# Unread matrix products in gaps of TensorE, and one operation for the next thresholds of the token choice

**Profiler page.** One profiled execution on the slowest core, in us unless ns is written; L12 is line 12 of the kernel. 1 busy time (PEld: TensorE's weight loads), 2 busy tenths in 40 slices (PEclk: granted clock), 3 DMA queues, 4 the chain that ended last, 5 costly groups with the idle time before them and its releaser, 6 DMA issues.

```text
span 2548.4 us, 39439 instructions; the slowest of 8 cores (2531.2 to 2548.4 us)
## 1 busy us (share of the span) xinstructions
PE 2195.9 (86%) x12059; PEld 1777.1 (70%) x12059; DVE 1364.5 (54%) x2508; ACT 905.9 (36%) x1565; POOL 487.4 (19%) x784
## 2 busy tenths in 40 slices
PE   5999999898886999994788899888889988888882
PEld 4755554477775888784677778777777777777772
DVE  5567777838885443465224344443444434444477
ACT  5478778847765444332011111111111111111124
POOL 0000000004551010001122222222222222222255
PEclk9999999999987999995699999999999999999996
DMA  8110001011102241116899999999999999999995
GB/s 239 30 25 13 13 17 38 1 40 34 34 26 95 80 130 55 50 75 205 270 331 336 335 334 332 333 333 334 332 331 334 334 332 331 331 330 335 334 320 193
DMA packets 105842, 508.06 MB, mean 199 GB/s; under 512 B 15573, under 2 KB 16618, under 8 KB 71274
## 3 DMA queue, kind: packets, MB, share of 16 engines
q0 software_dynamic: 90432, 461.78, 57.5%
q1 hardware_dynamic: 15210, 43.76, 5.5%
HBM read 484.51 MB, written 26.21 MB: 200 GB/s over the span
## 4 chain that ended last, share of the span: by engine, by line
PE 58%; DMA 18%; DVE 11%; issue 7%; ACT 4%; POOL 1%; DVEq 1%; ACTq 0%; PEld 0%; PEldq 0%; SPq 0%; POOLq 0%
DMA SR<-w_gate_up 14%; PE psum L1774 12%; PE psum L1801 6%; PE psum L512 6%; PE psum L392 6%; PE psum L1199 5%; PE psum L499 4%; DVE acc L1921 3%; PE psum L1787 3%; PE psum L1743 3%; PE psum L483 2%; PE psum L238 2%; DMA RB<-w_gate_up 1%; PE psum L1759 1%; PE psum L847 1%
## 5 line engine op out<-in xcount | busy, mean ns | idle before, releaser
L1774 PE MATMUL psum<-RB,SR 128*128 128x256 f32 x3264 | 455.2, 295 | 54.0 <-DMA SR<-w_gate_up 52.6
L1774 PEld LDWEIGHTS psum<-RB,SR 128*128 128x128 f32 x3264 | 431.1, 201 | 86.7 <-issue 79.9
L1905 DVE TENSOR_TENSOR RB<-sgt,psum 128x256 fp32r<-128x256 f32 x256 | 107.6, 420 | 626.6 <-ACT sgt L1844 616.2
L1844 ACT ACTIVATE sgt<-psum 128x256 f32<-128x256 f32 x256 | 98.3, 384 | 882.9 <-PE psum L1774 882.8
L1921 DVE TENSOR_TENSOR acc<-acc,psum 128x512 f32<-128x512 f32 x480 | 307.0, 680 | 1.4 <-PE psum L1801 1.1
L599 ACT ACTIVATE SR<-psum 128x1024 fp32r<-128x1024 f32 x256 | 257.1, 1027 | 68.9 <-PE psum L499 61.3
L1801 PE MATMUL psum<-RB 128*128 128x512 f32 x960 | 268.6, 401 | 9.4 <-DVE RB L1912 8.7
L1712 POOL DMA_DIRECT2D SR<-w_down x204 | 108.9, 534 | 725.8 <-PE psum L1787 702.2
L1787 PE MATMUL psum<-SR,RB 128*128 128x512 f32 x816 | 223.0, 395 | 20.4 <-DVE RB L1905 20.4
L392 PE MATMUL psum<-RA,SR 128*128 128x512 f32 x896 | 229.5, 405 | 3.5 <-DVEq L150 1.8
L637 DVE TENSOR_TENSOR zacc<-zacc,SR 128x1024 f32<-128x1024 f32 x160 | 195.9, 1224 | 28.7 <-ACT SR L599 18.3
(11 more groups left out here) (311 smaller groups left out, 3277.9 us busy)
## 6 DMA issues: line engine op xcount, KB each, us to landing
SR<-w_gate_up POOLq DMA_DIRECT2D x204, 1024.0 KB, 17.7
SR<-w_down POOLq DMA_DIRECT2D x204, 512.0 KB, 15.1
RB<-w_gate_up POOLq DMA_DIRECT2D x52, 1024.0 KB, 17.8
RB<-w_down POOLq DMA_DIRECT2D x52, 512.0 KB, 15.3
x<-x SPq DMA_DIRECT2D x16, 512.0 KB, 6.6
SR<-w_hg POOLq DMA_DIRECT2D x16, 512.0 KB, 4.2
kvw<-w_kv POOLq DMA_DIRECT2D x16, 512.0 KB, 4.0
h<-wos SPq DMA_DIRECT2D x16, 512.0 KB, 2.6
```

Of the source, the lines that this page charges most:

```text
L1774: ins = pe.matmul(ps[4 + f % 2][:, h * 256:(h + 1) * 256], wgu_b[i][:, h, j, :], xs3[ex % 2][:, j, :], start=j == 0, stop=j == 7)
```

**Starting point.**

| what | value |
|---|---|
| time, median of 3 runs | 2539.93 us (2535.13 to 2596.72) |
| span of the profiled execution, slowest core | 2548.4 us (cores 2531.2 to 2548.4) |
| mean granted TensorE clock of the cores | 0.933 to 0.940 |
| TensorE busy | 2195.9 us (86%) |
| VectorE busy | 1364.5 us (54%) |
| ScalarE busy | 905.9 us (36%) |
| the chain that ended last | PE 58%, DMA 18%, DVE 11%, issue 7%, ACT 4% |

**Task.**

```python
# x (8, 2048, 1024), mem (8, 256, 1024); one layer; all float32
h = layer_norm(x, emb_ln_g, emb_ln_b)
u = einsum('bld,dc->blc', h, w_in)
hg_out = hgrn2_group(...)             # gated linear recurrence, 4 heads, both directions
da_out = diff_attention_group(...)    # differential attention, 4 heads
mix = einsum('blc,cd->bld', concatenate([hg_out, da_out], -1), w_mix_out)
h = layer_norm(alpha * h + mix, ln1_g, ln1_b)
h = layer_norm(alpha * h + memory_cross_attention(h, mem, wq, wk, wv, wo), ln2_g, ln2_b)
h = layer_norm(alpha * h + expert_choice_moe(h, w_router, w_gate, w_up, w_down), ln3_g, ln3_b)

def expert_choice_moe(h, w_router, w_gate, w_up, w_down):      # 16 experts, D_FF 2048
    cap = 2 * L // 16                                          # 256 tokens for each expert
    aff = softmax(einsum('bld,de->ble', h, w_router), axis=-1)
    gates, idx = top_k(swapaxes(aff, 1, 2), cap)
    xs = h[idx]
    a = silu(einsum('becd,edf->becf', xs, w_gate)) * einsum('becd,edf->becf', xs, w_up)
    y = einsum('becf,efd->becd', a, w_down) * gates[..., None]
    return scatter_add(idx, y)
```

**Change tried.** A new function of TensorE's stream, `keep_clock_pe(pe, bank, n)`, issues n products of 128x128 by 128x320 of constants into a bank of PSUM that nobody reads at that time. It is called ahead of mixing (75), in the output projection before the last two tiles (26), ahead of the affinities' transposes (14), in each of the 14 rounds (7), after the rounds (4), after the positions (26), and after the first expert's list (34). In a round the next thresholds are made from the number of hits and a base in one operation; the lower bound and the base are made while the counts are being added. The thresholds and their outcomes of all rounds are kept, and the last lower bound is the largest threshold that passed.

```diff
--- before.py
+++ after.py
@@ -158,6 +158,11 @@
             sp.dma_start(out=gB, in_=lng_d[k].partition_broadcast(128)).then_inc(s_lnp, 16)
             sp.dma_start(out=bB, in_=lnb_d[k].partition_broadcast(128)).then_inc(s_lnp, 16)
 
+        def keep_clock_pe(pe, bank, n):
+
+            for _ in range(n):
+                pe.matmul(ps[bank][:, 0:320], onesR, zsel_t[:, :], start=True, stop=True)
+
         mv, rstd, nmr = stt[:, 12:14], stt[:, 14:15], stt[:, 15:16]
         mean, var = stt[:, 12:13], stt[:, 13:14]
         st6 = stt[:, 0:12].rearrange("p (a b) -> p a b", b=6)
@@ -939,6 +944,8 @@
                         square_sum_hg_pe(pe, 5 * (k - NB + 1) + i + 1)
             for n in range(11, 16):
                 square_sum_hg_pe(pe, n)
+            pe.wait_ge(s_oa, 16)
+            keep_clock_pe(pe, 7, 75)
 
         def square_sum_hg_pe(pe, n):
             if n == 0:
@@ -1474,6 +1481,8 @@
                     if t >= 2:
                         pe.wait_ge(s_lnx, 32 + t - 1)
                     project_pe(pe, t, w_o, s_wom)
+                if t == 16:
+                    keep_clock_pe(pe, 7, 26)
                 if 2 <= t < 18:
                     pe.wait_ge(s_woy, 2 * (t - 1))
                     if t >= 3:
@@ -1537,8 +1546,11 @@
         mx, rs = Fb(2560, 16), Fb(2576, 16)
         mask, tri = rmask_t[:, 0:256], rmask_t[:, 256:384]
         affT, maskT, grp = Fb(3072, 256), Fb(3328, 256), Fb(3584, 128)
-        low, hits, cnt3, thr3, over3 = Fb(3712, 1), Fb(3713, 1), Fb(3716, 3), Fb(3720, 3), Fb(3728, 3)
-        step3, most3 = Fb(3732, 3), Fb(3736, 3)
+        low, hits, cnt3 = Fb(3712, 1), Fb(3713, 1), Fb(3716, 3)
+        tested, passed = Fb(3744, 3 * NITER), Fb(3792, 3 * NITER)
+        thr3 = [tested[:, 3 * i:3 * i + 3] for i in range(NITER)]
+        over3 = [passed[:, 3 * i:3 * i + 3] for i in range(NITER)]
+        step3, most3, base3 = Fb(3732, 3), Fb(3736, 3), Fb(3740, 3)
         signs, under = Fb(5248, 256), Fb(5504, 256)
         s_tri, s_acc = sem("tri_loaded"), sem("h2_back")
         s_rex, s_rv, s_bis, s_cnt = sem("router_exp"), sem("router_vector"), sem("bisect_vector"), sem("bisect_counts")
@@ -1571,15 +1583,18 @@
                 pool.wait_ge(s_h2s[i], 128)
 
         def rt_pe(pe):
+            keep_clock_pe(pe, 5, 14)
             pe.wait_ge(s_rv, 5)
             for h in range(2):
                 ins = pe.transpose(ps[3][:, 128 * h:128 * h + 128], aff[:, 128 * h:128 * h + 128], ident)
             ins.then_inc(s_aft, 1)
             pe.wait_ge(s_grp, 16)
             for it in range(NITER):
-                pe.wait_ge(s_bis, 5 * it + 4)
+                keep_clock_pe(pe, 5, 7)
+                pe.wait_ge(s_bis, 6 * it + 3)
                 pe.wait_ge(s_rex, it + 2)
                 pe.matmul(ps[it % 2][:, 0:3], grp, cnt3, start=True, stop=True).then_inc(s_cnt, 1)
+            keep_clock_pe(pe, 5, 4)
             pe.wait_ge(s_rv, 6)
             for h in range(2):
                 ins = pe.transpose(ps[3][:, 128 * h:128 * h + 128], maskT[:, 128 * h:128 * h + 128], ident)
@@ -1591,21 +1606,23 @@
             for d in range(1, 16):
                 ins = pe.matmul(ps[2][:, 16 * d:256], onesR, mask[:, 0:256 - 16 * d], start=False, stop=d == 15)
             ins.then_inc(s_pos, 1)
+            keep_clock_pe(pe, 5, 26)
 
         def rt_act(act):
             act.wait_ge(s_rv, 2)
             act.activation(aff, aff, AF.Exp).then_inc(s_rex, 1)
             act.wait_ge(s_afc, 1)
             for it in range(NITER):
-                act.wait_ge(s_bis, 5 * it + 2)
-                act.activation(signs, affT, AF.Sign, bias=thr3[:, 2:3], scale=-1.0, accum_out=cnt3[:, 2:3]).then_inc(s_rex, 1)
+                act.wait_ge(s_bis, 6 * it + 1)
+                act.activation(signs, affT, AF.Sign, bias=thr3[it][:, 2:3], scale=-1.0, accum_out=cnt3[:, 2:3]).then_inc(s_rex, 1)
 
         def rt_dve(dve):
             for i in range(3):
                 dve.memset(step3[:, i:i + 1], float(i + 1))
-                dve.memset(thr3[:, i:i + 1], (i + 1) / 4.0)
+                dve.memset(thr3[0][:, i:i + 1], (i + 1) / 4.0)
                 dve.memset(most3[:, i:i + 1], (T - CAP, T - CAP, T - 2 * CAP)[i])
-            dve.memset(low, 0.0).then_inc(s_bis, 2)
+            dve.memset(low, 0.0)
+            dve.memset(hits, 0.0).then_inc(s_bis, 1)
             lg = te(ps[6][:, 0:256])
             dve.wait_ge(s_lgt, 16)
             dve.tensor_reduce(mx, lg, axis=AX.X, op=ALU.max).then_inc(s_rv, 1)
@@ -1621,18 +1638,25 @@
             dve.tensor_copy(affT, ps[3][:, 0:256]).then_inc(s_afc, 1)
             dve.wait_ge(s_afc, 1)
             for it in range(NITER):
-                quarter, n = 4.0 ** -(it + 1), 5 * it
+                quarter, n = 4.0 ** -(it + 1), 6 * it
                 total = ps[it % 2][:, 0:3]
-                dve.wait_ge(s_bis, n + 2)
+                dve.wait_ge(s_bis, n + 1)
                 for i in range(2):
-                    dve.tensor_scalar((maskT, under)[i], affT, thr3[:, i:i + 1], 0.0, ALU.is_lt, ALU.add, accum_out=cnt3[:, i:i + 1]).then_inc(s_bis, 1)
+                    dve.tensor_scalar((maskT, under)[i], affT, thr3[it][:, i:i + 1], 0.0, ALU.is_lt, ALU.add, accum_out=cnt3[:, i:i + 1]).then_inc(s_bis, 1)
+                dve.scalar_tensor_tensor(low, hits, 4.0 * quarter, low, ALU.mult, ALU.add).then_inc(s_bis, 1)
+                dve.wait_ge(s_bis, n + 4)
+                dve.scalar_tensor_tensor(base3, step3, quarter / 4, low.broadcast_to([128, 3]), ALU.mult, ALU.add).then_inc(s_bis, 1)
 
                 dve.wait_ge(s_cnt, it + 1)
-                dve.scalar_tensor_tensor(over3, total, 1.0, most3, ALU.mult, ALU.is_le, accum_out=hits).then_inc(s_bis, 1)
-                dve.wait_ge(s_bis, n + 5)
-                dve.scalar_tensor_tensor(low, hits, quarter, low, ALU.mult, ALU.add).then_inc(s_bis, 1)
+                dve.scalar_tensor_tensor(over3[it], total, 1.0, most3, ALU.mult, ALU.is_le, accum_out=hits).then_inc(s_bis, 1)
                 dve.wait_ge(s_bis, n + 6)
-                dve.scalar_tensor_tensor(thr3, step3, quarter / 4, low.broadcast_to([128, 3]), ALU.mult, ALU.add).then_inc(s_bis, 1)
+                if it + 1 < NITER:
+                    dve.scalar_tensor_tensor(thr3[it + 1], hits.broadcast_to([128, 3]), quarter, base3, ALU.mult, ALU.add).then_inc(s_bis, 1)
+
+            dve.tensor_tensor(passed, passed, tested, ALU.mult).then_inc(s_bis, 1)
+            dve.wait_ge(s_bis, 6 * NITER + 1)
+            dve.tensor_reduce(low, passed, axis=AX.X, op=ALU.max).then_inc(s_bis, 1)
+            dve.wait_ge(s_bis, 6 * NITER + 2)
             dve.tensor_scalar(maskT, affT, low, None, ALU.is_ge).then_inc(s_rv, 1)
             dve.wait_ge(s_aft, 2)
             dve.tensor_copy(mask, ps[3][:, 0:256]).then_inc(s_rv, 1)
@@ -1803,6 +1827,7 @@
 
         def moe_pe(pe):
             list_pe(pe, 0)
+            keep_clock_pe(pe, 5, 34)
             pe.wait_ge(s_ixv, 3)
             for q in range(4):
                 xs_piece_pe(pe, 0, q)
```

**After the run.** The edit hardly moved the run time (-0.31%).

The changed kernel took 2528.47 us (median of 7 runs, 2525.5 to 2570.96), the kernel before 2538.0 us beside it. The ratio is 0.9969, 95% interval 0.9957 to 0.998: about 8 us faster, within 2%. Some runs of every kernel are some per cent longer, with a lower granted clock on some cores; ratios, intervals and mean spans leave these out.

What follows compares the result with a forecast made beforehand. A chain of small VectorE and TensorE steps, with TensorE at half clock, was taken as the bound. Its terms summed to near 20 us gained, less 1.5 for a dipping clock: 2521 us forecast, between 2509 and 2535.

Steps and rivals of the forecast that it cites:

- the start of mixing: Ahead of mixing, products on the chain halve if the clock holds: about 2.4 us of 4.8 gained.
- the output projection: Last transposes and logits give 1.0 and 3.4 us, less 0.6 for the products' overrun: about 4 us.
- the choice of tokens: Rounds 6 us, list 3.3, positions and transposes around the rounds some 2; the reflection counts 11.3 us.
- the first gather and gate_up: Behind the first list, the first gather's transposes and gate_up were to gain some 2 us.
- a clock that dips: Over the whole sum of gains, 1.5 us taken off in case the clock dips.
- TensorE at half clock set part of the pace of the choice: From the waits through the choice, a VectorE-TensorE chain sets the pace, with TensorE's clock at 0.50.
- The forecast of the rounds: Each of 14 rounds loses a 0.26 us VectorE step and some 0.2 of its small product: 6 us.
- the list's 3.3 us: The first expert's list, behind the choice's rounds, was to gain 3.3 us.
- The term of some 2 us for the positions and the transposes around the rounds: Around the rounds, in the choice of tokens, positions and transposes were to gain some 2 us together.
- the chain's gain reaches the end whole: The chain decides when the first expert starts, so its gain should reach the kernel's end almost whole.
- DMA share of 0.51: At 1225 to 1240 us the weights' DMA share is only 0.51: the full ring waits for the first gate_up.
- The price of an unread product: An unread 320-column product takes about 0.29 us at half clock and 0.145 at full.

**Why the prediction was wrong in size.**

The forecast was 17 us faster, from a chain of small steps that would run at full TensorE clock; 8 us were measured (ratio 0.9969, interval 0.9957 to 0.998). The direction and the place were right; two terms were nearly empty and one had the wrong sign. In the forecast's terms, as means over the eight cores: the start of mixing was to give 2.4 us and gave 0.1, the output projection 4 and gave 0.8, the choice of tokens 11.3 and gave 8.9, the first gather and gate_up 2 and took 1.8 more. That is 19.7 us forecast, less 1.5 for a clock that dips, against 8.0. The failed step is that the clock would hold wherever unread products were put, so that every product on the chain would take half its time; and a gather asked for earlier found the DMA queues full.

**The main cause of the gain is the shorter choice of tokens.** It lets the experts' weight DMA go on sooner. Both parts of the change do it: with the unread products alone the kernel took 0.9971 of the time before (0.9949 to 0.9992), with the thresholds alone 1.0001 (0.9972 to 1.0031), the mean span of the cores being 6.4 and 3.7 us shorter. From the choice's first constant to the issue of the first gather it took 60.1 us before and 51.2 after, 8.9 us less. A part of that was lost at the gather: the first gate_up came 7.1 us sooner. The weights' DMA stands idle between the filling of its ring and the first refill; in the choice's first 100 us all DMA together moved 28.5 MB before and 31.0 after. At the 336 GB/s of the experts' stage those 2.5 MB are 7.4 us. With 0.9 us from the stages ahead that makes 8.3, by the chain up to the first gate_up 8.0; the measured time gained about 8, and in a second measurement 10 (0.9959, interval 0.9934 to 0.9984).

**That TensorE at half clock set part of the pace of the choice was right.** With all products removed and only the thresholds in one operation, the clock stayed at 0.50 in the rounds, a round took 2.36 us and the choice 56.7 us. With both it was 0.94 and 2.16 us. With the products alone it was 0.78, and the choice took 56.8 us. So the parts gave 3.4 and 3.3 us alone and 8.9 together: in shorter rounds the same seven products came with a higher granted clock, and so did the positions and the list behind them. The forecast of the rounds, 14 x 0.45 = 6.3 us, agrees with 14 x (2.63 - 2.16) = 6.6 on the slowest cores (6.2 on the mean of eight), and the list's 3.3 us came in full (6.96 to 3.63). The term of some 2 us for the positions and the transposes around the rounds was mis-sized: these products themselves gained 0.8, and three losses that the forecast lacked took more. The 14 products at the choice's start found the clock at half, took 4.07 us, and held the affinities' transposes back from 3.3 to 3.9 us after the choice's start. The 26 products behind the positions took 5.59 us where 4.86 were idle, and the list began 0.6 us later behind the positions. The two operations that take the largest threshold that passed cost 0.2.

**That the clock would hold through mixing's start failed.** The term was 2.4 us; from mixing's first product to the first logits it gained 0.1 (242.7 to 242.6 us, mean of eight cores). On the slowest core the 75 products ended 3.74 us before mixing could begin, the clock was back at half at its start, and the first tile took 3.42 us instead of 3.72. With 98 products the idle time was 0.51 us, the tile took 2.05 us, and the stretch 240.4 us. So the size of the term was about right and the gap was not filled; that these 2.3 us reach the kernel's time isn't shown (0.9975, interval 0.9949 to 1.0001, with both gaps filled).

**That it would hold through the last transposes and logits failed too.** The term was about 4 us; the projection gained 0.8. The 26 products kept one group of transposes at full clock (1.04 us for 1.94). Then came 16 logit products, 1.89 us of idle time, and half clock again: the last 32 logit products took 6.85 us as before. With 13 more products ahead of the last tile's transposes they took 4.42, and the projection 102.7 us against 106.4. The forecast had priced 26 products in one gap and let them pay for two.

**That the first gather and gate_up would give 2 us had the wrong sign.** They took 1.8 us more on the mean: 0.9 less in the transposes, 2.8 more in the gather (4.9 to 7.7 us from issue to the first transposes, 10.1 on the slowest core). The list is now ready while seven slots of weights and the tokens' rows are still coming in, DMA share 1.03, and the gather waits behind them. Asked for ahead of two of the slots, it took 5.9 us from issue to the first transposes, and landed in 4.3 to 5.3 us on the first core. The Trainium skill, page "DMA: Bandwidth & Descriptors", section "Queues, rings and completion order", has descriptors on each DMA engine consumed in ring order, in its paragraph on the queues of SyncE and ScalarE. The weights and the gather come from GpSimd here, and the trace agrees for their queue: on the slowest core the last of the weights' 8 KB packets starts at 1222 us, 6 us after the gather was issued, and the 4 KB packets that follow are as many as the last slot's down weights and the gathered rows have left.

**That the chain's gain reaches the end whole was right only through the DMA.** I had read the DMA share of 0.51 ahead of the first refill as a sign that the chain is what counts. What the end followed is the length of the stretch in which the DMA stood idle. With the gather asked for ahead of two ring slots the first gate_up started 2.2 us sooner than in the changed kernel, but the DMA ran dry earlier (0 GB/s for 5 us) and moved 29.2 MB in the 100 us, and its time was no better: 0.9992 of before (0.9965 to 1.0019), beside 0.9959 (0.9934 to 0.9984) for the changed kernel in a second measurement. Three kernels measured together, with the thresholds alone, with the products alone and with the gather ahead of two slots, moved 29.5, 29.5 and 29.2 MB; their first gate_up started at 66.8, 66.7 and 61.0 us, and the experts ended at 1338.2, 1337.2 and 1336.2 us.

**The price of an unread product was right.** I took 0.145 us at full clock; the 34 products behind the list took 5.23 us, and nearly all of them started 0.147 us after the one before. The Trainium skill, page "TensorE: Matmul & The Clock Gate", section "Wait — 56ns, not 53.3ns?", has N / 2.4 GHz + 2.5 ns from start to start for back-to-back products, which would be an estimate of 0.136 us for 320 columns. The measured 0.147 is longer and decides.

**What to carry to other kernels.**

An unread product buys full clock only for work that follows it closely: look at how long TensorE is idle between the last of them and the work they are for, and at each further gap by itself. Price them at half clock too, since some will run at it and overrun their gap. Where weights stream through a ring and the DMA is the limit behind it, read what the DMA moved by a fixed time behind the first refill; here that, not the start of the first consumer, went with the end. A chain that is made shorter can bring a small DMA forward into the time when the queues are full, so price it again there.

**What the runs showed of the hardware.**

- The clock fell around short idle stretches: behind 75 products and 3.74 us of idle time it was at half from 0.2 us into mixing, though 2.4 to 2.6 us of idle time left it at full on two cores of the changed kernel and at half on two others. Behind 26 products, 16 narrow ones and 1.89 us idle it was at half for the next 8.39 us (granted clock 0.52), as a window of the changed kernel's slowest core shows:

```profile
1157.85:1166.24 8.39, 8.21 (x40) 8.10 (x40) 0.69 (x1) 0.59 (x1) 0.00 (x0) 0.52 0.15 62
```

- The same seven products in each round came with a granted clock of 0.94 where a round was 2.16 us and of 0.78 where the thresholds were made the old way (a round of 2.53 us on the mean). Even so the clock fell to half at least twice within the choice on every core of the changed kernel.
- The pace of the weights' DMA differed between batches of executions by up to 1.2% (332.5 to 336.4 GB/s over 1.1 ms), which is 15 us of this kernel and twice the effect studied; within a batch it agreed within 0.1%.
